# Expert w1 and w3 in separate 1024-column chunks, with 512-wide silu, product and hi/lo split of the inner activations

### Which function is being tuned?

```python
def _swiglu(h, w1, w3, w2):
    return (jax.nn.silu(h @ w1) * (h @ w3)) @ w2

def _moe(h, router, w1, w3, w2):
    ...
    logits = (hf @ router).astype(jnp.float32)
    top_v, top_i = lax.top_k(logits, TOP_K)
    top_w = jax.nn.softmax(top_v, axis=-1)
    gates = jnp.sum(jax.nn.one_hot(top_i, N_EXPERTS, dtype=jnp.float32) * top_w[..., None], axis=-2).astype(h.dtype)
    y = jnp.zeros_like(hf)
    for e in range(N_EXPERTS):
        y = y + gates[:, e:e + 1] * _swiglu(hf, w1[e], w3[e], w2[e])
    return y.reshape(b, t, d)
```

### What does the change do?

w1 and w3 now come in chunks of their own: for each of the first three blocks of 1024 inner columns two chunks of w1 (rows 0 to 511, rows 512 to 1023), then two of w3; for the last 512 columns one chunk of w1 and one of w3 with all 1024 rows. There are still 14 up chunks of 2 MB, with one transfer each instead of two. PE accumulates 1024 columns of w1 in banks 0 and 1 and of w3 in banks 2 and 3. silu, product, turn and the hi/lo split of the inner activations work on 512 columns, seven times in an item instead of fourteen, at quarters listed in four tables.

```diff
+UP_WIDE = 1024
+UP_BLOCKS = -(-D_EXPERT // UP_WIDE)
...
+WIDE_UPS = 4 * (UP_BLOCKS - 1)
+TURNS = D_EXPERT // 512
+def up_chunk(j):
+    if j < WIDE_UPS:
+        return j // 4, (j % 4) // 2, j % 2
+    return UP_BLOCKS - 1, j - WIDE_UPS, 0
+def up_end(block, mat):
+    return 4 * (4 * block + 2 * mat + 2 if block < UP_BLOCKS - 1 else WIDE_UPS + mat + 1)
+SILU_AT = {up_end(h // 2, 0) + 3 + h % 2: h for h in range(TURNS)}
+EH_AT = {up_end(h // 2, 1) + 3 + h % 2: h for h in range(TURNS)}
+TURN_AT = {up_end(h // 2, 1) + 2 + 2 * (h % 2): h for h in range(TURNS)}
+HE_AT = {up_end(h // 2, 1) + 7 + 2 * (h % 2): h for h in range(TURNS)}
...
 def expert_landed(j):
-    return 16 * sum(2 if m < UPS else 1 for m in range(j % RING, j + 1, RING))
+    return 16 * len(range(j % RING, j + 1, RING))
...
-        e_silu, e_h = reg(21504, 2, 256), reg(22016, 2, 256)
+        e_h = reg(21504, 2, 512)
...
-                        up(n, 256 * j, A["o_exp_w1"][0, e], A["o_exp_w3"][0, e])
+                        block, mat, part = up_chunk(j)
+                        w = A["o_exp_w3" if mat else "o_exp_w1"][0, e]
+                        if j < WIDE_UPS:
+                            put_in(n, slot(n, 4, UP_WIDE), cols(w, UP_WIDE * block, UP_WIDE, (512 * part, 512 * part + 512)))
+                        else:
+                            put_in(n, slot(n), cols(w, UP_WIDE * block, 512))
...
-                    for i in range(2):
-                        mm = pe.transpose(psum[:, 4 + j % 2, i * P:(i + 1) * P], e_h[:, j % 2, i * P:(i + 1) * P], ident)
+                    for i in range(4):
+                        mm = pe.transpose(psum[:, 4 + h % 2, i * P:(i + 1) * P], e_h[:, h % 2, i * P:(i + 1) * P], ident)
...
-                        if q % 4 == 0:
-                            pe.wait_ge(s_eh_ready, UPS * it + j + 1)
+                        block, mat, part = up_chunk(j)
+                        if q % 4 == 0 and part == 0:
+                            if mat == 0 and block:
+                                pe.wait_ge(s_up_silu, TURNS * it + 2 * block)
+                            elif mat:
+                                pe.wait_ge(s_eh_ready, TURNS * it + 2 * block + 2)
+                                pe.wait_ge(s_y_added, 4 * it + 2)
...
-                        k0 = 2 * (q % 4)
-                        mm = product(bank(j % 2), [(x_hi[:, k0 + k, :], x_lo[:, k0 + k, :], w[0][:, k, :], w[1][:, k, :])
-                                                   for k in range(2)], q % 4 == 0, q % 4 == 3)
+                        for i in range(2):
+                            if j < WIDE_UPS:
+                                k, to, first, last = 4 * part + q % 4, 2 * mat + i, True, True
+                            else:
+                                k, to, first, last = 2 * (q % 4) + i, 2 * mat, i == 0, i == 1
+                            mm = product(bank(to), [(x_hi[:, k, :], x_lo[:, k, :], w[0][:, i, :], w[1][:, i, :])],
+                                         first and part == 0 and q % 4 == 0,
+                                         last and q % 4 == 3 and (part == 1 or j >= WIDE_UPS))
...
-                    if q % 4 == 3 and 7 <= q < UP_QUARTERS + 4:
-                        turn(q // 4 - 1)
+                    if q in TURN_AT:
+                        turn(TURN_AT[q])
...
-                    if r == 3 and 1 <= j <= UPS:
...
-                        act.activation(e_silu[:, (j - 1) % 2, :], bank((j - 1) % 2)[:, 0:256], ACT.Silu).then_inc(s_up_silu, 1)
...
+                    if q in SILU_AT:
+                        h = SILU_AT[q]
+                        act.wait_ge(s_quarter_used, QUARTERS * it + SPLIT + up_end(h // 2, 0))
+                        if h >= 2:
+                            act.wait_ge(s_ht_ready, TURNS * it + h - 1)
+                        act.activation(e_h[:, h % 2, :], bank(h % 2), ACT.Silu).then_inc(s_up_silu, 1)
+                    if q in HE_AT:
+                        h = HE_AT[q]
+                        act.wait_ge(s_ht_ready, TURNS * it + h + 1)
+                        act.activation(he_hi[:, 4 * h:4 * h + 4, :].rearrange("p k s -> p (k s)"), bank(4 + h % 2), ACT.Copy
+                                       ).then_inc(s_he_hi, 1)
...
+                    if q in EH_AT:
+                        h = EH_AT[q]
+                        dve.wait_ge(s_quarter_used, QUARTERS * it + SPLIT + up_end(h // 2, 1))
+                        dve.wait_ge(s_up_silu, TURNS * it + h + 1)
+                        dve.tensor_tensor(e_h[:, h % 2, :], e_h[:, h % 2, :], bank(2 + h % 2 if h < TURNS - 1 else 2), ALU.mult
                                           ).then_inc(s_eh_ready, 1)
```

More of the change, by code:

```diff
@@ L958, in expert, with turn @@
             def expert(it):
[L960 to L965, removed]
-                    for i in range(2):
-                        mm = pe.transpose(psum[:, 4 + j % 2, i * P:(i + 1) * P], e_h[:, j % 2, i * P:(i + 1) * P], ident)
+                def turn(h):
+                    pe.wait_ge(s_eh_ready, TURNS * it + h + 3)
+                    pe.wait_ge(s_he_ready, TURNS * it + h + 1)
+                    if h < 2:
+                        pe.wait_ge(s_y_added, 4 * it + 3 + h)
+                    for i in range(4):
+                        mm = pe.transpose(psum[:, 4 + h % 2, i * P:(i + 1) * P], e_h[:, h % 2, i * P:(i + 1) * P], ident)
                     mm.then_inc(s_ht_ready, 1)
@@ L985, in expert @@
                             pe.wait_ge(s_put_sb, it + 1)
-                        if i % 2 == 0:
-                            pe.wait_ge(s_he_ready, UPS * it + i // 2 + 3)
+                        if i % 4 == 0:
+                            pe.wait_ge(s_he_ready, TURNS * it + i // 4 + 3)
                         for half in range(2):
@@ L1939, in expert @@
                                       w_hi[:, q % SPLIT, :].bitcast(F32), ALU.subtract).then_inc(s_split_lo, 1)
[L1940 to L1943, removed]
-                                          ).then_inc(s_eh_ready, 1)
[L1945 to L1948, removed]
+                    if q in EH_AT:
[3 more added lines that the diff above has]
+                        dve.tensor_tensor(e_h[:, h % 2, :], e_h[:, h % 2, :], bank(2 + h % 2 if h < TURNS - 1 else 2), ALU.mult
+                                          ).then_inc(s_eh_ready, 1)
+                    if q in HE_AT:
+                        h = HE_AT[q]
+                        k = slice(4 * h, 4 * h + 4)
+                        dve.wait_ge(s_he_hi, TURNS * it + h + 1)
+                        dve.tensor_tensor(he_lo[:, k, :].rearrange("p k s -> p (k s)"), bank(4 + h % 2),
                                           he_hi[:, k, :].rearrange("p k s -> p (k s)").bitcast(F32), ALU.subtract
```

### What did one profiled run look like?

One profiled execution on the slowest core, in us unless ns is written; L12 is line 12 of the kernel. 1 busy time (PEld: TensorE's weight loads), 2 busy tenths in 40 slices (PEclk: granted clock), 3 DMA queues, 4 the chain that ended last, 5 costly groups with the idle time before them and its releaser, 6 DMA issues.

```text
span 2686.3 us, 33947 instructions
## 1 busy us (share of the span) xinstructions
PE 2521.3 (94%) x11814; PEld 1944.5 (72%) x11814; DVE 1660.4 (62%) x2361; ACT 1318.9 (49%) x1869; POOL 56.6 (2%) x93
## 2 busy tenths in 40 slices
PE   6995889999889989999999999999999899998998
PEld 2443368888644768888888887888888677877997
DVE  2258142334422279898988889898989736643554
ACT  3111132234412267777777878787777513421443
POOL 0000000000040000000000000000000200000000
PEclk8997989999998989999999999999999999999999
DMA  9765122322112159999999999999999622223541
GB/s 378 249 210 200 43 83 94 94 86 97 64 35 94 48 160 364 321 379 310 372 315 381 309 381 309 351 338 341 351 335 358 253 92 74 92 110 136 188 178 57
DMA packets 388459, 579.64 MB, mean 216 GB/s; under 512 B 6688, under 2 KB 289440, under 8 KB 387744
## 3 DMA queue, kind: packets, MB, share of 16 engines
q1 hardware_dynamic: 388240, 578.12, 62.8%
q0 software_dynamic: 144, 0.52, 0.0%
HBM read 577.57 MB, written 1.05 MB: 215 GB/s over the span
## 4 chain that ended last, share of the span: by engine, by line
PE 78%; DVE 9%; DMA 6%; issue 3%; ACT 2%; DVEq 2%; SPq 0%; ACTq 0%
PE psum L655 21%; PE psum L662 16%; PE psum L664 16%; PE psum L663 16%; DMA ring<-in_o_exp_w 5%; DVE region_r L1938 3%; PE psum L675 2%; PE psum L696 1%; ACT region_r L1428 1%; DVE rstd L1577 1%; DVE region L1931 1%; DVE region L1689 1%; PE psum L895 1%; PE psum L894 1%; PE psum L967 1%
## 5 line engine op out<-in xcount | busy, mean ns | idle before, releaser
L662 PE MATMUL psum<-region_r 128*128 128x512 f32 (+1 forms) x2552 | 958.3, 376 | 26.9 <-DVE region_r L1753 12.2
L1938 DVE TENSOR_TENSOR region_r<-ring,region_r 128x1024 fp32r<-128x1024 f32 x756 | 892.9, 1221 | 85.5 <-ACT region_r L1428 62.6
L664 PE MATMUL psum<-region_r 128*128 128x512 f32 (+1 forms) x2552 | 942.5, 369 | 0.0
L663 PE MATMUL psum<-region_r 128*128 128x512 f32 (+1 forms) x2552 | 941.5, 369 | 0.0
L1428 ACT ACTIVATE region_r<-ring 128x1024 fp32r<-128x1024 f32 x756 | 778.9, 1058 | 204.0 <-PE psum L664 104.9
L662 PEld LDWEIGHTS psum<-region_r 128*128 128x128 f32 x2552 | 482.5, 189 | 126.2 <-issue 31.1
L664 PEld LDWEIGHTS psum<-region_r 128*128 128x128 f32 x2552 | 482.6, 189 | 81.6
L663 PEld LDWEIGHTS psum<-region_r 128*128 128x128 f32 x2552 | 483.1, 189 | 74.7
L655 PE MATMUL psum<-region,ring 128*128 128x256 f32 (+2 forms) x768 | 208.6, 432 | 19.2 <-DVE region L1794 8.7
L655 PEld LDWEIGHTS psum<-region,ring 128*128 128x128 f32 (+1 forms) x768 | 143.6, 189 | 83.8 <-issue 64.2
L655 PE MATMUL psum<-H,ring 128*128 128x256 f32 (+3 forms) x800 | 190.1, 402 | 9.0 <-ACT H L1256 6.1
(11 more groups left out here) (284 smaller groups left out, 1939.7 us busy)
## 6 DMA issues: line engine op xcount, KB each, us to landing
ring<-in_o_exp_w SPq DMA_DIRECT2D x252, 1024.0 KB, 9.0
ring<-in_o_exp_w SPq DMA_DIRECT2D x63, 2048.0 KB, 9.4
ring<-in_w_ada SPq DMA_DIRECT2D x24, 2048.0 KB, 8.5
ring<-in_w_ff SPq DMA_DIRECT2D x16, 2048.0 KB, 8.4
ring<-in_e_ffn_w SPq DMA_DIRECT2D x22, 1024.0 KB, 7.8
ring<-in_w_in SPq DMA_DIRECT2D x10, 2048.0 KB, 8.5
region<-in_e_w_in SPq DMA_DIRECT2D x4, 2048.0 KB, 16.2
ring<-in_e_ffn_w SPq DMA_DIRECT2D x4, 2048.0 KB, 7.9
```

The source lines that it names most:

```text
L662: pe.matmul(out, a_hi, b_hi, start=first, stop=False)
L663: pe.matmul(out, a_hi, b_lo, start=False, stop=False)
L664: mm = pe.matmul(out, a_lo, b_hi, start=False, stop=last)
L1938: dve.tensor_tensor(w_lo[:, q % SPLIT, :], ring[:, expert_slot(j), r * QUARTER:(r + 1) * QUARTER], w_hi[:, q % SPLIT, :].bitcast(F32), ALU ...
```

### How long did it take before?

| | us |
|---|---|
| median of 3 executions | 2686.18 (2685.8 to 2689.32) |
| the profiled execution, its own time | 2688.04 |
| the profile's span | 2686.3 |
| PE busy | 2521.3 (94%) |
| VectorE (DVE) busy | 1660.4 (62%) |
| ScalarE (ACT) busy | 1318.9 (49%) |
| split hi, ScalarE line 1428, 756 times | 778.9, 1058 ns each |
| split lo, VectorE line 1938, 756 times | 892.9, 1221 ns each |

### What was predicted before the run?

It saw three close limits in the expert stage: PE 5.69 us a chunk, transfers every 6.01 us, ScalarE waiting for DMA. 0.6 + 0.6 + 0.2 = 1.4 us an item, times nine, about 13 us: 2686 to 2673 us (2664 to 2684).

### Did it help?

Run time stayed within half a per cent, down by 0.2%.

| | before | after |
|---|---|---|
| median, 15 executions each | 2686.73 us (2682.88 to 2690.7) | 2681.56 us (2679.09 to 2683.37) |
| ratio, 95% interval | | 0.998 [0.9972, 0.9988] |
| the profiled execution | 2688.04 us, span 2686.3 | 2679.09 us, span 2677.3 |
| DMA packets in the span | 388459, 579.64 MB | 202120, 579.60 MB |

The two profiled executions lie 9 us apart, more than the medians. Not all of it is the change: PE starts the first product of the expert stage 974.1 us into the trace before and 971.6 us into the trace after, though the change leaves the code ahead of the stage alone, and over all eight traces of this case that start lies between 971.6 and 976.1 us. So single spans have to be read with care.

The account below looks back on a forecast made before the run.

Parts of the forecast that it names:

- 4 KB rows bring the transfers under PE's pace: Expert stage, up chunks: 12 of 14 get 4 KB rows and take 5.11 us instead of 6.01, under PE's 5.69 us.
- The transfers' term: Late up chunks in the expert stage: PE's stops of about 0.2 us plus restarts, about 0.6 us an item, go.
- seven turns of four transposes should cost 0.26 + 0.09 us each, 0.6 us less: PE's turns in an item: seven of four transposes cost 2.5 us, against 3.1 us for fourteen of two.
- The 0.2 us at an item's start: Item start, bound by VectorE and left as it is: 0.2 us allowed for half as many, 512-wide evictions.
- The way to slower that the prediction named: Bunched VectorE evictions stop PE 0.6 us in each of four blocks: 22 us more, about 2695 us; slower had chance 0.09.

### Why was the prediction wrong?

The forecast was 13 us less, 2673 us, as 0.6 us an item from transfers, 0.6 us from fewer turns and 0.2 us at an item's start, times nine. It came to 5.2 us less (2681.56 us, ratio 0.998 [0.9972, 0.9988]). The direction held; the size missed by more than half.

**The main cause of the gain: rows of 4 KB instead of 1 KB in the transfers of w1 and w3.** With these transfers alone and the compute of before, the kernel took 2677.6 us against 2686.85, 9.2 us less, more than the whole change gives. With the same rows but two transfers for each chunk it took 2674.4 us, so the number of transfers is not the cause. Before, a chunk with 1 KB rows landed every 6.01 us, while PE needs about 5.7 us (an estimate from its 24 products 0.227 us apart and a turn); in the last eight of the nine items ScalarE waited 80.1 us for transfers, after the change 6.0 us. The prediction's step that 4 KB rows bring the transfers under PE's pace held. The Trainium skill, "DMA: Bandwidth & Descriptors", section "Why small descriptors are slow (HBM only)", gives a fixed cost of about three cycles for each packet on trn2. By its beats of 32 bytes that would make 1 KB packets 7% slower than 4 KB packets, which is an estimate from the page. The traces agree in direction but not in size: with half the packets in the kernel (388459 to 202120), 1 KB rows take 18% longer than the 5.11 us in which a w2 chunk with 4 KB rows landed.

**The transfers' term was too small.** The 0.6 us in an item for PE's stops for late transfers was read from one item, and it was one of the quickest (127.73 us). The eight whole items before range from 127.66 to 128.49 us, mean 128.06; with wide transfers alone every item takes 127.03. The term is 1.03 us, 9.3 us over nine items, where the prediction had 5.4.

**The step that failed: "seven turns of four transposes should cost 0.26 + 0.09 us each, 0.6 us less".** A turn is the transposes of one piece of the inner activations, and the change makes seven turns of four out of fourteen of two. The two of an old turn held PE for 0.13 us, and the prediction doubled this. But transposes start 0.11 us apart, and only the last one is cheap, since the matmul starts 0.03 us behind it; so the 0.13 us of a pair was one full step and a short one. Four took 0.36 us. With the 0.09 us at the matmul behind it, a turn now costs 0.45 us, seven times 3.15 us in an item, against 14 x 0.22 = 3.1 us. Nothing is saved. The changed kernel with only two transposes in each turn took 2669.4 us, 12.2 us less than with four; 0.065 us each would have given 8 us.

**The 0.2 us at an item's start did not come.** The prediction allowed it for fewer evictions. PE loses time there at three matmuls, about 5.7, 7.4 and 9.1 us behind the first product: 0.16, 0.17 and 0.24 us before, 0.12, 0.24 and 0.24 us after, 0.6 us in all either way.

**What the changed compute gives back.** Items of the changed kernel take 127.17 us against 127.03 with wide transfers and the old compute: 0.14 us more, 1.2 us over nine items, where 0.8 us less in each was forecast. The turns are not the reason, as they cost the same; what makes the 0.14 us is not shown. With the transfers of before under it, the changed compute took 2705.3 us against 2686.85, 18.5 us slower: items of 129.68 us, with ScalarE's waits for transfers at 96.7 us. The way to slower that the prediction named, bunched evictions that the split buffers do not absorb, did not show in the changed kernel. In this one it may have a part, but PE's quicker start into an item would make the chunks late as well, and the two were not tried apart.

**A part that no term had.** Behind the last item, in code that the change leaves alone, the changed kernel took 562.4 to 562.7 us, and kernels with the old compute 558.3 to 560.2. Against the trace before it lost 2.6 us there. Of this, 0.77 us came right behind two stops of VectorE of 0.43 us each, which before stood at other instructions; for the other 1.84 us PE ran some matmuls more at a granted clock of 0.50, which is 1.2 GHz, before it was back at 2.4 GHz. With 21 instructions more on VectorE and 32 more on ScalarE ahead of the stage it took 557.3 us, and the median went from 2682.4 to 2679.4 us; the intervals of these two overlap. The stops on VectorE, for which the profile shows no releaser, stand exactly 128 instructions apart and stayed at the same place in the count when the added instructions moved the code. So a change of the number of instructions puts them on other code. Why PE's clock comes back later stays open: it happens at a slightly different matmul in each trace.

Put together from the runs: 9.2 us for the transfers, less 1.2 us in the items, less 2.5 to 3 us behind the stage, makes 5 to 5.5 us; the measured difference is 5.2 us. That it comes out so close is in part luck. The sum counts the first item like the eight others, though in the traces it gained 1.9 us and the whole stage 9.0 us, and where the stage begins differs by up to 4.5 us from trace to trace. So the parts are known to about a microsecond at best.

### What carries over to other kernels?

When a change has two parts, price them apart: here the transfers were worth 9.2 us, and the rest of the change took 4 us back, most of it behind the stage. Take a term from the mean over all items, not from one of them, above all where slow transfers build up a lag. And the cost of n pipelined instructions is not n/2 times what two of them add to a gap: look at the start of each one, or compare gaps with different n.

### What did the runs show of the hardware?

- Rows of 1 KB against rows of 4 KB, in chunks of 2 MB: 6.01 us against 5.11 us a chunk, 18% more, or 349 against 410 GB/s, with the DMA busy share at 1.10 and 1.03 (before, 1524 to 1559 us and 1564 to 1585 us). One or two transfers for a chunk made no difference to the items (127.03 us each).
- Transposes of 128 x 128 float32 between 512-column matmuls at the full granted clock: they start 0.11 us apart, and the matmul starts 0.03 us behind the last. Two add 0.13 us, four 0.36 us, and the step behind that matmul is 0.09 us longer in either case.
- VectorE stops for 0.42 to 0.45 us with no releaser in the profile. In the second block these stops stand exactly 128 of its instructions apart, 44 us and 62 us here. 21 instructions more ahead of the stage left the stops at the same numbers in the count and so put them on other instructions of the code.
- Behind waits of PE of up to 6.0 us the granted clock was 0.50 for some more matmuls in the changed kernel than before, 1.84 us in all. Unchanged code behind the stage took from 557.3 to 563.3 us in the eight traces.
